# Longer stretches of other matmuls around each batch sum of a stick-breaking attention, and through its last ticks

## The chip, the cores and the metric

The kernel runs on one Trainium2 chip, on 8 cores. Each core computes one of the 8 batch elements, and the cores exchange nothing. The metric is the device time of the slowest core in microseconds (us).

## What is computed

This is one block of a streaming encoder, cut here to what matters for the change (4096 tokens of width 1024, 8 heads of 64, 8 gating groups of 64):

```
h = rmsnorm(x) * g ;  q, k, v, z_a, u, v_b, z_b, g_a, g_b = split(h @ w_in)     # 1024 x 5632
# stick-breaking attention, for each head and each query t, over keys s < t:
z = q @ k.T / 8
log_w = log_sigmoid(z) + (sum over later keys s' < t of log_sigmoid(-z))
o_t = sum_s exp(log_w) * v_s ;   y_a = o * silu(z_a)
y_b = gelu(u) * (spatial mix of layernorm(gelu(v_b))) * silu(z_b)
out = rmsnorm(x + (sigmoid(g_a) * (y_a @ w_up_a) + sigmoid(g_b) * (y_b @ w_up_b)) @ w_out)
```

## The kernel before, in words

**Two streams on TensorE.** The attention is one stream. It is cut into 576 units, a unit being 128 keys by 512 queries for two heads. A unit's scores ("z", `pe_z`, lines 885 and 889) go into one of two PSUM tiles `lp`. ScalarE takes the sigmoid of them into a ring of 28 slots in SBUF (`act_sig`, line 1080). VectorE multiplies each slot into a running product inside its sum block (`dve_pr`, line 1403). The other stream is everything else: 648 "fills", each of which uses one of three PSUM banks `ps` in turn. A fill is a projection of the input (lines 780 and 783), a transpose (763), a difference of v (790, 792), and then, for each of the 8 token tiles, gelu inputs (812, 818), gates "ga" and "gb" (825), the spatial mix "s" (832), up-projections "pa" and "pb" (848) and the output projection "o" (858). Fill number f needs the bank of fill f-3 emptied. `by_act` says which fills ScalarE empties ("v", "u", "ga", "gb", some of the input projections), VectorE empties the others. A fill of 4096 columns is eight matmuls of 512 columns, and TensorE issues it in two pieces of four.

**The sums.** Units are collected in 43 batches, with 76 sum blocks of 4 to 16 units. When the last scores of a batch have been through ScalarE and VectorE, ScalarE loads another function table and takes the logarithm of each block's product (`act_ln`, line 1090). TensorE sums the logarithms over keys (`pe_c`, line 899: one pair of matmuls for the block itself and one pair for each earlier block of the same chain), and ScalarE exponentiates the result (`act_x`, line 1096). Then it loads the sigmoid's table again for the next scores. VectorE scales four slots at a time by the exponential (`dve_x`, line 1411), and TensorE multiplies them with the differences of v into an output bank (`pe_o`, line 917, eight matmuls for a group of four units). The sum needs the same two tiles `lp` as the scores. Sixteen batches, those of the second half of a long chain, have one sum, whose line 899 has two pairs for earlier blocks ahead of the pair for its own. The others have two sums (the first three batches four).

**The order.** A list `ENT` of 652 ticks holds the scores and sums in the order in which TensorE and ScalarE go through them. `PE_TO[r]` says up to how many columns of fills TensorE shall have issued by tick r, and `DO_TO[r]` up to which fill the other engines shall have emptied. Between sums both follow a line through fixed points (`ideal`). Around the sums of a batch `sums_plan` writes the entries of `PE_TO`: AHEAD columns after the batch's last scores and ahead of its first sum, BETWEEN columns between sums, BEHIND columns after the last sum and ahead of the next scores. `reach` cuts each of these where a fill would need a bank that isn't planned to be free. Behind these entries `PE_TO` catches up with the line, so that a few ticks after the sums the same fills have been issued, whatever the three numbers are. Up to two fills (`NEARLY`) are in `EARLY`: VectorE empties them right behind the last product, ahead of the logarithm's end, so that their banks come free. They have to end inside the columns planned around the sums.

**The last ticks.** Ticks 652 to 656 have no scores or sums. In tick 652 VectorE has the last four groups to scale (140 to 143), and TensorE has the output group 139; in tick 655 TensorE has the output groups 140 to 143; in tick 656 VectorE finishes the last chain, which the first "pa" of the last token tile waits for. Gates of the last token tile ("ga" and "gb" from channel block 2 on) are held for the end, and their results go to ring slots. In TensorE's program (`pe_main`) the call `along.to(pe_to(r + 1))` stands under `if r < NTK`, so that from tick 652 on no fill is issued until all output groups are; then `along.to(TOTAL)` issues all that is left. SyncE's program, which loads weights and inputs, calls `along.to(pe_to(r))` in every tick up to the last. Its loads wait for the fill that last used the buffer (`t_f`).

Of the kernel before, what the change touches and what calls it, by code (L numbers as in the profile page):

```python
# [22 lines left out]
def build_nc(S):  # L23
# [344 lines left out]

    AHEAD, BETWEEN, BEHIND, PSTEP, DSTEP, NEARLY, SLACK = 4200, 600, 2100, 7000, 20000, 2, 1
    EARLY, EARLY_AT = set(), {}
    PE_TO, DO_TO = [PACE[0][1]], [PACE[0][1]]

# [86 lines left out]
    def pe_to(r):  # L461
        return PE_TO[min(r, LAST_TICK)]
# [282 lines left out]
    def pe_setup(e):  # L745
        e.wait_ge(g_wsb, 1)
        for g in range(8):
            fc, gg = g // 2, g % 2
            ins = e.matmul(OB[gg * 64:(gg + 1) * 64, fc * 128:(fc + 1) * 128], lhsT=nOnes[:, 0:64],
                           rhs=wsT3[:, g, :], start=True, stop=True)  # L750
        ins.then_inc(t_rsum, 1)
# [123 lines left out]
    def pe_z(e, k):  # L875
        s, i = UNITS[k]
        ch, base, G, k0, b, r0, _ = SBS[s]
        qt, p = chains[ch]
        ps = pe_slot(e, TICK["z", k])
        diag = base == 512 * qt  # L880
        if k == 0 or SBS[UNITS[k - 1][0]][0] != ch:
            e.wait_ge(d_q[ch % 4], 16 * (ch // 4 + 1))
            emptied(e, "mm", qt, 7)
        for hh in range(2):
            ins = e.matmul(ps[:, hh * 512:(hh + 1) * 512], lhsT=kT[HP[hh], p, base + i:base + 128 * G:G],  # L885
                           rhs=qb[ch % 4][HP[hh], :], start=True, stop=not diag)
        if diag:
            for hh in range(2):
                ins = e.matmul(ps[:, hh * 512:(hh + 1) * 512], lhsT=ident, rhs=NEGM[:, 3 - i:515 - i],  # L889
                               start=False, stop=True)  # L890
        ins.then_inc(t_z, 1)

    def pe_c(e, s):
        first = SBS[s][6]
        ps = pe_slot(e, TICK["c", s])
        for j in range(first, s + 1):
            e.wait_ge(a_ln, j + 1)
            for hh in range(2):
                ins = e.matmul(ps[:, hh * 512:(hh + 1) * 512], lhsT=nLater if j == s else nOnes,  # L899
                               rhs=Lb[j % 3][:, hh * 512:(hh + 1) * 512], start=(j == first), stop=(j == s))  # L900
        ins.then_inc(t_c, 1)

    def pe_o(e, g):
        e.wait_ge(v_x, g + 1)
        for k in range(4 * g, 4 * g + 4):
            s, i = UNITS[k]
            ch, base, G, k0, b, r0, first_sb = SBS[s]
            if k == U0[b]:
                e.wait_ge(d_dv[b % 2], 16 * sum(len(SB_OF[i]) for i in range(b % 2, b + 1, 2)))
            first = k == SBS[first_sb][3]  # L910
            if first:
                if ch == 0:
                    e.wait_ge(v_negb, 4)
                else:
                    e.wait_ge(v_y, ch)
            for hh in range(2):
                ins = e.matmul(OB[HP[hh], :], lhsT=dvb[b % 2][:, r0 + i, hh * 64:(hh + 1) * 64],  # L917
                               rhs=ring[:, k % NRING, hh * 512:(hh + 1) * 512], start=first, stop=(k == CH_END[ch]))
        ins.then_inc(t_o, 1)

    def pe_main(e):
        along = Along(pe_fill(e))
        along.to(PACE[0][1])
        pe_setup(e)
        for r in range(LAST_TICK):
            for g in O_AT.get(r, []):
                pe_o(e, g)
            if r < NTK:
                kind, x = ENT[r]
                if kind == "z":  # L930
                    pe_z(e, x)
                else:
                    pe_c(e, x)
                along.to(pe_to(r + 1))
        along.to(TOTAL)


# [561 lines left out]
    with nc.Block() as block:  # L1499
        @block.sync  # L1500
        def _(e):
            sp_main(e)

        @block.tensor
        def _(e):
            pe_main(e)

        @block.scalar
        def _(e):
            act_main(e)  # L1510

        @block.vector
        def _(e):
            dve_main(e)

        @block.gpsimd
        def _(e):
            pool_main(e)
# [54 lines left out]
```

## Time and profile before

| | us |
|---|---|
| time of the kernel, median of 3 runs | 1782.92 (1782.49 to 1782.97) |
| span of the profiled execution, slowest core (core 0) | 1782.0 |
| spans of the eight cores | 1768.6 to 1782.0 |
| TensorE busy, of the span | 1483.2 (83%) |
| VectorE, ScalarE busy | 1211.3, 1158.1 |
| chain that ended last: TensorE, VectorE, "issue", ScalarE, DMA | 52%, 15%, 14%, 11%, 6% |

The first number is what the change is timed by. The span is one execution under the profiler; the profiled execution has no other time of its own than this span and the 0.9 us by which the median of the runs stands above it. Busy TensorE includes the modelled ends of its matmuls, so it isn't a share of its peak. An engine's idle time counts only where it is on the chain that ended last.

### The profile page before, as it was taken

What the parts mean: (1) busy time and instruction counts of PE and PEld (TensorE: products, weight loads), DVE (VectorE), ACT (ScalarE), POOL (GpSimd) and SP (SyncE); (2) the same over time, 40 slices, a digit from 0 to 9 for tenths busy, and PEclk for the clock granted to TensorE, in tenths of its full rate; (3) what the DMA queues carried; (4) which work ended last, traced back from release to release, by engine and by line L of the source; (5) the groups of instructions that cost most, each with busy time, mean ns of one, the idle gap of its engine ahead of it and who ended that gap; (6) DMA issues with size and microseconds to landing.
All of it is one profiled execution on the core that took longest, in us unless ns stands there. A gap on an engine that the chain in (4) does not pass through costs nothing.

```text
span 1782.0 us, 26461 instructions; the slowest of 8 cores (1768.6 to 1782.0 us)
## 1 busy us (share of the span) xinstructions
PE 1483.2 (83%) x7287; PEld 555.4 (31%) x7287; DVE 1211.3 (68%) x1676; ACT 1158.1 (65%) x1420; POOL 164.9 (9%) x164
## 2 busy tenths in 40 slices
PE   2668888988988798989889888888988897899786
PEld 1323333333332333333233323322333332233233
DVE  1323555767767866966877686678778667867955
ACT  1234777678788577866866676585667567677731
POOL 2101110210000000200200110010001002000101
PEclk9889999999999999999999999998999899999989
DMA  9579565653723335424443532343353233335324
GB/s 183 170 116 164 130 136 107 140 112 85 144 79 101 116 117 169 144 87 130 143 136 107 191 111 89 125 142 113 125 183 125 86 131 139 117 108 197 113 107 142
DMA packets 123804, 229.84 MB, mean 129 GB/s; under 512 B 49808, under 2 KB 88080, under 8 KB 116496
## 3 DMA queue, kind: packets, MB, share of 16 engines
q1 hardware_dynamic: 80448, 195.66, 34.1%
q0 software_dynamic: 43216, 32.51, 11.0%
q8 instruction: 64, 1.05, 0.2%
q14 instruction: 76, 0.62, 0.1%
HBM read 202.05 MB, written 53.35 MB: 143 GB/s over the span
## 4 chain that ended last, share of the span: by engine, by line
PE 52%; DVE 15%; issue 14%; ACT 11%; DMA 6%; DVEq 1%; POOL 0%; ACTq 0%; SPq 0%; POOLq 0%
PE ps L825 9%; PE ps L780 8%; PE lp L885 8%; PE ps L917 6%; PE ps L848 5%; PE ps L858 4%; PE lp L889 3%; DVE ring L1403 3%; PE lp L899 3%; ACT L L1090 3%; ACT L1090 3%; DVE ring L1411 3%; ACT ring L1080 2%; PE ps L783 2%; PE ps L812 2%
## 5 line engine op out<-in xcount | busy, mean ns | idle before, releaser
L1080 ACT ACTIVATE ring<-lp 128x1024 f16<-128x1024 f32 x576 | 585.1, 1026 | 418.8 <-PE lp L885 252.4
L1403 DVE TENSOR_TENSOR ring<-ring 128x1024 f16<-128x1024 f16 x500 | 343.5, 687 | 157.5 <-ACT ring L1080 148.0
L1411 DVE TENSOR_TENSOR ring<-ring,X 128x4096 f16<-128x4096 f16 x144 | 328.9, 2286 | 81.8 <-ACT X L1096 81.5
L885 PE MATMUL lp<-q,kT 64*128 64x512 bf16 x1152 | 253.1, 436 | 34.4 <-ACT ring L1080 16.7
L825 PE MATMUL ps<-U 128*128 128x512 bf16 x1024 | 257.0, 387 | 7.3 <-DVE U L1207 3.9
L780 PE MATMUL ps<-U 128*128 128x512 bf16 x768 | 192.0, 391 | 13.6 <-DVE U L1264 8.8
L917 PE MATMUL ps<-ring,dvb 128*64 128x512 f16 x1152 | 161.4, 404 | 26.1 <-DVE ring L1411 25.8
L885 PEld LDWEIGHTS lp<-q,kT 64*128 64x128 bf16 x1152 | 78.5, 132 | 276.0 <-issue 274.5
L848 PE MATMUL ps<-U 128*128 128x512 bf16 x512 | 132.0, 392 | 15.6 <-DVE U L1338 10.8
L818 PE MATMUL ps<-U 128*128 128x512 bf16 x512 | 136.5, 405 | 6.3 <-ACT U L1056 3.9
L899 PE MATMUL lp<-L,cstb 128*128 128x512 f16 x272 | 80.3, 409 | 72.2 <-ACT L L1090 71.9
L858 PE MATMUL ps<-U 128*128 128x512 bf16 x512 | 126.8, 386 | 8.3 <-DVE U L1382 7.6
L825 PEld LDWEIGHTS ps<-U 128*128 128x128 bf16 x1024 | 91.3, 99 | 133.6 <-issue 46.0
L780 PEld LDWEIGHTS ps<-U 128*128 128x128 bf16 x768 | 71.4, 100 | 107.0 <-issue 37.4
L1487 POOL TENSOR_TENSOR st<-st,nh 128x1 f32<-128x1 f32 x32 | 21.4, 668 | 860.5 <-DVE st L1386 860.3
L1311 DVE TENSOR_TENSOR U<-ps,U 128x512 f16<-128x512 f32 x116 | 79.0, 684 | 29.0 <-PE ps L848 27.9
L917 PEld LDWEIGHTS ps<-ring,dvb 128*64 128x64 f16 x1152 | 57.0, 113 | 121.4 <-issue 95.1
L1096 ACT ACTIVATE X<-lp 128x1024 f16<-128x1024 f32 x76 | 76.7, 1016 | 27.1 <-PE lp L899 27.0
L1090 ACT ACTIVATE L<-ring,tiny 128x1024 f16<-128x1024 f16 x76 | 84.2, 1142 | 0.5
L812 PE MATMUL ps<-U 128*128 128x512 bf16 x256 | 68.5, 406 | 17.8 <-DVE U L1316 11.1
L889 PE MATMUL lp<-cstb 128*128 128x512 bf16 x256 | 79.2, 391 | 0.0
L1483 POOL TENSOR_TENSOR st<-st,nh 128x16 f32<-128x16 f32 x16 | 58.8, 3672 | 214.0 <-DVE st L1359 214.0
(98 smaller groups left out, 1504.3 us busy)
## 6 DMA issues: line engine op xcount, KB each, us to landing
U<-w_s SPq DMA_DIRECT2D x64, 768.0 KB, 4.8
U<-w_s SPq DMA_DIRECT2D x42, 1024.0 KB, 7.0
U<-x SPq DMA_DIRECT2D x60, 512.0 KB, 7.0
out<-U POOLq DMA_DIRECT2D x32, 512.0 KB, 3.7
hT_s<-U SPq DMA_DIRECT2D x8, 1024.0 KB, 6.3
U<-hT_s SPq DMA_DIRECT2D x8, 1024.0 KB, 8.5
dvb<-dv_s SPq DMA_DIRECT2D x20, 256.0 KB, 5.8
dvb<-dv_s SPq DMA_DIRECT2D x36, 128.0 KB, 4.0
```

Of the source, the lines that this page charges most:

```text
L780: ins = e.matmul(ps, lhsT=W1[:, c, col:col + 128], rhs=hT1[t % 2][:, c, :], start=(c == 0), stop=(c == 7))
L818: ins = e.matmul(ps, lhsT=w[:, c, m * 128:(m + 1) * 128], rhs=hT3[:, c, :], start=(c == 0), stop=(c == 7))
L825: ins = e.matmul(ps, lhsT=w[:, o + c * 128:o + (c + 1) * 128], rhs=hT3[:, c, :], start=(c == 0), stop=(c == 7))
L848: ins = e.matmul(ps, lhsT=w[:, o + c * 128:o + (c + 1) * 128], rhs=(ya3 if kind == "pa" else gs3)[:, c, :], start=(c == 0), stop=(c == 3))
L858: ins = e.matmul(ps, lhsT=mT3[:, c, b * 128:(b + 1) * 128], rhs=w[:, c, :], start=(c == 0), stop=(c == 7))
L885: ins = e.matmul(ps[:, hh * 512:(hh + 1) * 512], lhsT=kT[HP[hh], p, base + i:base + 128 * G:G], rhs=qb[ch % 4][HP[hh], :], start=True, sto ...
L899: ins = e.matmul(ps[:, hh * 512:(hh + 1) * 512], lhsT=nLater if j == s else nOnes, rhs=Lb[j % 3][:, hh * 512:(hh + 1) * 512], start=(j == ...
L917: ins = e.matmul(OB[HP[hh], :], lhsT=dvb[b % 2][:, r0 + i, hh * 64:(hh + 1) * 64], rhs=ring[:, k % NRING, hh * 512:(hh + 1) * 512], start= ...
L1080: e.activation(out=ring[:, k % NRING, :], in_=ZP[TICK["z", k] % 2], func=AF.Sigmoid, scale=-0.125).then_inc(a_sig, 1)
L1090: e.activation(out=Lb[s % 3], in_=ring[:, kl % NRING, :], func=AF.Ln, bias=tiny).then_inc(a_ln, 1)
L1403: e.tensor_tensor(out=ring[:, k % NRING, :], in0=ring[:, (k - 1) % NRING, :], in1=ring[:, k % NRING, :], op=ALU.mult).then_inc(v_pr, 1)
L1411: e.tensor_tensor(out=ring[:, k:k + 4, :], in0=ring[:, k:k + 4, :], in1=Xb[s % 4].unsqueeze(1).to_broadcast([128, 4, 1024]), op=ALU.mult). ...
```

## The change

Three numbers of the plan change, and one line of TensorE's program moves out of the `if`. AHEAD goes from 4200 to 8200 columns, BETWEEN from 600 to 1100, BEHIND from 2100 to 3100. The call that issues fills up to the plan's entry is made in the ticks behind the last scores and sums too. ScalarE's, VectorE's, GpSimd's and SyncE's programs keep their text; where they read `PE_TO`, `DO_TO` or `EARLY` they get the new plan.

```diff
-    AHEAD, BETWEEN, BEHIND, PSTEP, DSTEP, NEARLY, SLACK = 4200, 600, 2100, 7000, 20000, 2, 1
+    AHEAD, BETWEEN, BEHIND, PSTEP, DSTEP, NEARLY, SLACK = 8200, 1100, 3100, 7000, 20000, 2, 1
...
                 if kind == "z":
                     pe_z(e, x)
                 else:
                     pe_c(e, x)
-                along.to(pe_to(r + 1))
+            along.to(pe_to(r + 1))
         along.to(TOTAL)
```

## Rows read from the trace of the kernel before

**Rows 1.** The page: span, and busy time of each engine.

```profile
span 1782.0 us, 26461 instructions; the slowest of 8 cores (1768.6 to 1782.0 us)
PE 1483.2 (83%) x7287; PEld 555.4 (31%) x7287; DVE 1211.3 (68%) x1676; ACT 1158.1 (65%) x1420; POOL 164.9 (9%) x164
```

**Rows 2.** Waits of TensorE: engine, line, waited for, total us, times, longest us.

```profile
PE lp L899 <- ACT L L1090: 71.9, 42, 3.0
```

**Rows 3.** Timeline of TensorE around two batches' sums: start us, us, what.

```profile
957.38 1.90 PE L825 MATMUL ps<-U 128*128 128x512 bf16 x8
961.24 1.63 PE L899 MATMUL lp<-L,cstb 128*128 128x512 f16 x6 [1.96 <-ACT L L1090]
962.71 1.02 PE L825 MATMUL ps<-U 128*128 128x512 bf16 x4
963.66 0.43 PE L885 MATMUL lp<-q,kT 64*128 64x512 bf16 x2
...
967.81 1.02 PE L825 MATMUL ps<-U 128*128 128x512 bf16 x4 [0.65 <-ACT U L1019]
...
1028.43 2.05 PE L899 MATMUL lp<-L,cstb 128*128 128x512 f16 x6 [2.54 <-ACT L L1090]
```

**Rows 4.** Timeline of ScalarE around the first of these batches' sums.

```profile
958.65 1.28 ACT L1090 ACT_TABLE_LOAD   x1
959.95 2.19 ACT L1090 ACTIVATE L<-ring,tiny 128x1024 f16<-128x1024 f16 x2
962.04 2.00 ACT L1096 ACTIVATE X<-lp 128x1024 f16<-128x1024 f32 x2
964.24 1.28 ACT L1080 ACT_TABLE_LOAD   x1 [0.19 <-PE lp L885]
965.53 1.02 ACT L1080 ACTIVATE ring<-lp 128x1024 f16<-128x1024 f32 x1
...
966.97 0.59 ACT L1019 ACTIVATE U<-ps 128x512 f16<-128x512 f32 x1
```

**Rows 5.** Timeline of TensorE around a batch's only sum.

```profile
989.21 1.90 PE L858 MATMUL ps<-U 128*128 128x512 bf16 x8
990.94 1.03 PE L899 MATMUL lp<-L,cstb 128*128 128x512 f16 x4
993.06 0.59 PE L899 MATMUL lp<-L,cstb 128*128 128x512 f16 x2 [1.09 <-ACT L L1090]
```

**Rows 6.** Timeline of ScalarE where a piece of fill stands between two sums.

```profile
1428.33 1.00 ACT L1096 ACTIVATE X<-lp 128x1024 f16<-128x1024 f32 x1
1430.00 1.02 ACT L1096 ACTIVATE X<-lp 128x1024 f16<-128x1024 f32 x1 [0.67 <-PE lp L899]
```

**Rows 7.** Timeline of TensorE from the last sum to the end.

```profile
1714.69 0.59 PE L899 MATMUL lp<-L,cstb 128*128 128x512 f16 x2 [2.07 <-ACT L L1090]
...
1716.84 1.92 PE L917 MATMUL ps<-ring,dvb 128*64 128x512 f16 x8
1719.17 1.05 PE L917 MATMUL ps<-ring,dvb 128*64 128x512 f16 x8 [0.42 <-DVE ring L1411]
...
1725.67 1.92 PE L917 MATMUL ps<-ring,dvb 128*64 128x512 f16 x8 [1.15 <-DVE ring L1411]
1727.52 12.91 PE L825 MATMUL ps<-U 128*128 128x512 bf16 x56
1740.27 13.98 PE L848 MATMUL ps<-U 128*128 128x512 bf16 x64
```

**Rows 8.** Timeline of VectorE in the same stretch.

```profile
1716.63 8.90 DVE L1411 TENSOR_TENSOR ring<-ring,X 128x4096 f16<-128x4096 f16 x4 [4.66 <-ACT X L1096]
```

**Rows 9.** Stretches, core 0: us, busy PE, PEld, DVE, ACT, POOL; then granted clock, DMA share, GB/s.

```profile
961.00:965.00 4.00, 3.75 (x17) 1.48 (x18) 2.14 (x2) 3.81 (x5) 0.00 (x0) 1.00 0.16 56
...
1028.00:1032.00 4.00, 3.57 (x10) 1.06 (x10) 3.90 (x6) 3.25 (x4) 0.00 (x0) 0.64 0.00 0
...
1716.50:1727.50 11.00, 7.24 (x41) 2.51 (x40) 8.90 (x4) 2.34 (x3) 0.00 (x0) 0.81 0.00 0
```

## The prediction

> **What bounds the kernel now.** I read the page first. TensorE is busy for 1483.2 of 1782.0 us, and neither VectorE nor ScalarE is near it [rows 1], so TensorE's order sets the pace wherever nobody stops it. The view of waits says who stops it. The largest entry is the sums' wait for the logarithm: 71.9 us in 42 stops, 1.71 us each [rows 2]. It is this wait that the change aims at, so the question is not whether 71.9 us of idle time can be filled, but how much of it is given back a few microseconds later. Then I read three timelines: a batch with two sums, a batch with one, and the end of the kernel.
>
> In the two-sum batch the last scores start at 957.02. TensorE does eight matmuls of fills from 957.38 and then stands for 1.96 us until 961.24 [rows 3]. The sum can't be earlier, whatever TensorE does: ScalarE loads the table at 958.65 and starts the logarithms at 959.95 [rows 4]. ScalarE is seamless from there: logarithms until 962.14, exponentials until 964.04, then 0.19 us of waiting for the next scores, the table load at 964.24, the sigmoid at 965.53, and at 966.97 the emptying of a gate's bank [rows 4]. For that bank TensorE stops again, 0.65 us, until 967.81 [rows 3]. So behind this sum the pace is ScalarE's, not TensorE's.
>
> **The plan, worked out.** I went through the planner's rules with both sets of numbers. The price of a piece of four matmuls is a quarter of 16 matmuls: 64 take 13.98 us [rows 7], so a matmul is 0.218 us and a piece 0.87 us. Ahead of the first sum 34 of the 43 batches get exactly two pieces more (1.74 us). Three batches change nothing there, six change by less or by small matmuls. Ticks later `PE_TO` is the same in both plans, so no work is added; it is only done earlier. The fills in `EARLY` go from 67 to 74, so VectorE empties seven more banks ahead of time and ScalarE seven fewer.
>
> **Term 1, the stall ahead of a sum.** In the two-sum batch eight more matmuls end about 1.74 us later, inside the stall of 1.96 us [rows 3]. The sum is on time, and TensorE is 1.74 us ahead in its fills behind it. In a one-sum batch there is less room, because two pairs for earlier blocks stand between the fills and the wait [rows 5]: these four start at 990.94 and take 0.87 us, so the block's own pair could go at 991.81 and goes at 993.06, 1.25 us later. With 1.74 us more fills it comes 1.74 - 1.25 = 0.49 us late. TensorE is 1.25 us ahead, but everything that hangs on the sum is 0.49 us behind.
>
> On ScalarE's rules for a table load there is something to weigh. The row shows 1.28 us for the load, and the logarithm starts 0.02 us behind it [rows 4]. The Trainium skill (ScalarE: Activation LUTs, What ACT_TABLE_LOAD costs) adds a drain of about 1.38 us to every switch of the table. By that the sum would be ready 1.38 us later, no fill of the new plan could make it late, and the 0.49 us above would be nothing. The row has no such gap, so the trace doesn't agree here, and I keep the 0.49 us.
>
> **Term 2, what follows.** I laid both plans beside the trace for all 43 batches and looked for the next place at which TensorE really stands (for a bank, for a sigmoid or for scaled slots). In 28 it comes within 20 us of the batch's last scores, as at 967.81. There the gain is gone: TensorE only comes earlier to the same release. In about ten batches nothing stops it until its lead is worth something; with the smallest margin met on the way each keeps 0.4 to 1.3 us, some 8 us together (in two of them by one more early emptied gate).
>
> **Term 3, sums and scores that come later.** (a) Ten one-sum batches have the 0.49 us: 4.9 us. (b) In six two-sum batches BETWEEN now lets a piece in between the two sums where none was. What that does is seen where the kernel before already has one: the second exponential starts 0.67 us after the first ended [rows 6], where rows 4 have the two without a gap. 6 x 0.67 = 4.0 us. (c) In seven batches BEHIND lets a second piece in ahead of the next scores. ScalarE waits 0.19 us for those already [rows 4], so the piece comes in full: 7 x 0.87 = 6.1 us. Together 15.0 us if ScalarE or VectorE sets the pace behind each of them, nothing if it does at none. I take about half, 8 us. Terms 2 and 3 cancel; bounds of the two together: 15.0 us worse, and better by what the main rival below gives.
>
> **Term 4, the end of the kernel.** This is the surest gain. From 1716.63 VectorE scales four slot groups in 8.90 us [rows 8], and TensorE has nothing but the output groups that wait for them: four stops, the first of 0.42 and the last of 1.15 us, from 1716.84 to 1727.52 for five groups, of which an undisturbed one takes 1.05 us [rows 7]; with the 2.07 us ahead of the last sum's own pair [rows 7] TensorE has at least 1.57 + 2.07 = 3.6 us of shown idle time, and with the two stops between them (left out of the rows) 5.8 us. In the new plan seven pieces (28 matmuls) stand between output groups 139 and 140, and two more have been done around the last sum, 36 matmuls or 7.85 us. Group 139 ends at 1718.76 [rows 7]; 28 matmuls more end at 1724.9. Four output groups of 1.05 us, by then all scaled but the last at 1725.5, end at 1729.1, against 1727.5 before. Gain 7.85 - 1.55 = 6.3 us. What runs behind is TensorE's alone (56 and 64 matmuls without a stop [rows 7]), so the gain arrives at the end; banks are emptied at 0.6 us for 1.74 us of fills, and SyncE already follows the plan in these ticks. Bounds: 2 us if a bank or a weight load stops the new fills, and 7.9 us if all 5.8 us come back and what the low clock of this stretch costs (0.81 over 11 us [rows 9], so 0.19 x 11 = 2.1 us of work lost to the lower level of 1.2 GHz).
>
> **The sum.** 1782.0 in the profile, which stands 0.9 us under the median; against the median 1782.9 - 6.3 = 1776.6, and about 1 us for what the clock gives back in the last ticks and around sums (at most 2.1 us in the last ticks alone): 1775.6.
>
> **Rivals.**
> (R1) The fill of the stalls really pays. If each of the 34 batches kept 1.25 us it would be 42.5 us, and with term 4 the time 1734. For it: TensorE holds over half of the chain that ended last. Against: the second stop in rows 3, which the two pieces don't move. There is a mechanism that would help it. Around the sum at 1028 the granted clock was 0.64 over 4 us after TensorE had stood 2.54 us, while at 961 it was 1.00 after a stop of 1.96 [rows 9, 3]; a dip to 1.2 GHz like this loses about 0.36 x 4 = 1.4 us of TensorE's work, and were there one at every third sum, that would be 20 us. The Trainium skill (TensorE: Matmul & The Clock Gate, Part 1) has activity release the throttle, so that filled stalls keep the clock up; by this rule the dips at the sums would go. But the lead is kept only where nobody stops TensorE next, and the stop that follows is longer by what was filled, so dips move rather than go. A halfway case, 15 us kept, gives 1761.6. Chance of 1734 to 1766 together: 0.14.
> (R2) Slower: ScalarE's chain behind the sums decides. All 15.0 us of term 3 count and none of the 8 us of term 2: 1782.9 - 6.3 + 15.0 = 1791.6. It decides from the point at which over 9.9 us of the 15.0 are on the path, as then term 4 is outweighed by more than 3.6 us. For: ScalarE is seamless in rows 4. Against: behind the one-sum batches a part of them meets no stop, so their 0.49 us is swallowed by TensorE's own work. Chance 0.12.
> (R3) No change to be measured, 1782: the body loses what the end gains, or a load stops the new fills of the last ticks. Chance 0.20.
> (R4) The plan's numbers do nothing, because pieces of 2048 columns and `reach` cut them. Excluded by the worked plan: 34 batches move.
>
> **How the numbers follow.** My case, 1770 to 1779, has 0.54; R1 0.14, R2 0.12, R3 0.20. A measurement here tells 0.2% (3.6 us) from no change. Faster 0.54 + 0.14 = 0.68, with R1's low end left out of the range; same 0.20; slower 0.12. The range reaches to R1's halfway case and to most of R2: 1758 to 1788.
>
> **What would show it.** In the profile after: the entry L899 <- L1090 falls from 71.9 to under 20 us, but waits of fills and scores for ScalarE and VectorE rise by 35 us or more (term 2); the second exponential and the table load come 0.5 to 0.9 us later in the batches of term 3; line 917's waits lose about 4 us at the end, and from the last sum to the end it takes 6 to 7 us less (term 4). It would be wrong if the waits of fills stay as they are (R1), or if the last ticks show a stop for a bank.

## The result, and the profile after

The changed kernel takes 1803.76 us (median of 4 runs, 1797.31 to 1807.61) against 1782.95 (4 runs, 1782.49 to 1785.19) of the kernel before: a ratio of 1.0115, 95% interval 1.0091 to 1.0140. It is slower by 20.8 us, where 1775.6 was forecast and 1788 was the end of the range. In some executions of any of these kernels one die's cores show a lower granted clock and the time is longer; the times below are medians over the others. Two lines of its page, of the slowest core, answer to [rows 1]:

```profile
span 1799.2 us, 26340 instructions; the slowest of 8 cores (1786.2 to 1799.2 us)
PE 1472.4 (82%) x7150; PEld 561.4 (31%) x7287; DVE 1215.6 (68%) x1682; ACT 1156.0 (64%) x1418; POOL 165.8 (9%) x164
```

The other engines' busy time hardly moved, and the six instructions more on VectorE and two fewer on ScalarE go with the seven banks that are now emptied early. TensorE's busy time and count can't be compared (137 of its matmul records are missing on this core; the weight loads are 7287 as before). So TensorE's rows are compared on core 0, whose records are complete in both traces; ScalarE's records are complete on all eight cores. The view of waits of TensorE, after (engine, line, waited for: total us, times, longest):

```profile
PE lp L885 <- ACT ring L1080: 45.3, 32, 4.6
...
PE ps L917 <- DVE ring L1411: 22.3, 15, 3.0
PE ps L832 <- DVE U L1376: 20.1, 7, 6.2
PE lp L899 <- ACT L L1090: 17.9, 25, 2.8
```

The wait of the sums is filled as planned, from 71.9 us [rows 2] to 17.9. Before, the first and third of these entries were 16.7 and 11.9 us: they grew by 28.6 and 8.2. The third is no wait for a bank: line 832 is the spatial mix, and line 1376 the layer norm of VectorE that it reads. On this view alone the change looks like a trade of 54.0 us for 36.8, and nothing in it says 20 us slower. The other side is in ScalarE's waits. First those of the kernel before:

```profile
ACT X L1096 <- PE lp L899: 27.0, 31, 2.3
...
ACT L1080 <- PE lp L885: 9.5, 31, 1.3
```

and those after:

```profile
ACT X L1096 <- PE lp L899: 45.6, 33, 3.9
...
ACT L1080 <- PE lp L885: 12.3, 28, 1.3
```

ScalarE now waits 18.6 us longer for the sums, and the longest single wait went from 2.3 to 3.9 us. The sums come late.

**Where they come late.** Batch 22 has one sum. Timeline of TensorE on core 0, after (start us, us, what; in brackets idle time and what ended it):

```profile
934.11 0.44 PE L885 MATMUL lp<-q,kT 64*128 64x512 bf16 x2
934.48 1.90 PE L848 MATMUL ps<-U 128*128 128x512 bf16 x8
937.37 1.89 PE L825 MATMUL ps<-U 128*128 128x512 bf16 x8 [1.00 <-DVE U L1300]
939.09 1.46 PE L899 MATMUL lp<-L,cstb 128*128 128x512 f16 x6
940.39 1.89 PE L825 MATMUL ps<-U 128*128 128x512 bf16 x8
942.21 0.66 PE L885 MATMUL lp<-q,kT 64*128 64x512 bf16 x4
```

ScalarE in the same stretch, after:

```profile
937.04 1.15 ACT L1090 ACTIVATE L<-ring,tiny 128x1024 f16<-128x1024 f16 x1
940.70 1.02 ACT L1096 ACTIVATE X<-lp 128x1024 f16<-128x1024 f32 x1 [2.52 <-PE lp L899]
942.79 1.28 ACT L1080 ACT_TABLE_LOAD   x1 [1.06 <-PE lp L885]
944.08 1.02 ACT L1080 ACTIVATE ring<-lp 128x1024 f16<-128x1024 f32 x1
```

VectorE, after:

```profile
935.83 0.69 DVE L1403 TENSOR_TENSOR ring<-ring 128x1024 f16<-128x1024 f16 x1 [3.66 <-ACT ring L1080]
936.44 0.68 DVE L1300 CAST U<-ps 128x512 f16<-128x512 f32 x1
```

The eight matmuls of line 825 at 937.37 are the added ones. Their bank is one of those that VectorE empties early (in the plan of before as well, where they stand behind the sum and needn't wait for it), and VectorE does so only behind the last product of the batch, which is line 1403: the CAST ends at 937.12, 3.0 us after the last scores started. TensorE stands 1.00 us for it and then needs 1.72 us for the pieces, so line 899 starts at 939.09, where the logarithms have been ready since 938.19 (937.04 + 1.15), and the two pairs for earlier blocks still stand ahead of the block's own. The same batch in the kernel before, TensorE:

```profile
930.18 1.03 PE L899 MATMUL lp<-L,cstb 128*128 128x512 f16 x4
932.29 0.59 PE L899 MATMUL lp<-L,cstb 128*128 128x512 f16 x2 [1.09 <-ACT L L1090]
```

and ScalarE:

```profile
933.04 1.02 ACT L1096 ACTIVATE X<-lp 128x1024 f16<-128x1024 f32 x1 [0.89 <-PE lp L899]
934.26 1.28 ACT L1080 ACT_TABLE_LOAD   x1 [0.20 <-PE lp L885]
```

Counted from the start of the batch's last sigmoid (928.66 before, 934.70 after) the exponential starts at 4.38 and 6.00, 1.62 us later, and the table load at 5.60 and 8.09, 2.49 us later: to the late sum comes a second piece of BEHIND (0.87 us) ahead of the scores at 942.21. The load comes only when the wait for the scores has ended, so late scores delay load and sigmoid together.

The worst case is between two sums. Batch 11, TensorE, after:

```profile
588.43 0.60 PE L899 MATMUL lp<-L,cstb 128*128 128x512 f16 x2
591.22 1.02 PE L825 MATMUL ps<-U 128*128 128x512 bf16 x4 [2.19 <-DVE U L1296]
592.08 1.03 PE L899 MATMUL lp<-L,cstb 128*128 128x512 f16 x4
```

and before:

```profile
592.01 1.60 PE L899 MATMUL lp<-L,cstb 128*128 128x512 f16 x6
593.44 1.02 PE L825 MATMUL ps<-U 128*128 128x512 bf16 x4
594.40 0.44 PE L885 MATMUL lp<-q,kT 64*128 64x512 bf16 x2
595.45 1.89 PE L825 MATMUL ps<-U 128*128 128x512 bf16 x8 [0.61 <-DVE U L1296]
```

The wait for line 1296's bank is in both. Before it stands behind the sums and the next scores and costs 0.61 us of TensorE's fills; after, it stands ahead of the second sum. With the piece itself (0.86 us) and the 0.65 us by which the first sum is late already, the second comes 3.7 us late.

Not every stop ahead of a sum is for a bank. Batch 26, TensorE, after:

```profile
1078.95 0.41 PE L832 MATMUL ps<-wsb,U 128*64 128x128 bf16 x8 [1.61 <-DVE U L1376]
1080.26 0.41 PE L832 MATMUL ps<-wsb,U 128*64 128x128 bf16 x8 [0.89 <-DVE U L1300]
```

Here two of the added pieces are spatial mix. The first waits 1.61 us for the layer norm, the second 0.89 us for a bank, and the sum is 3.05 us late.

**The count.** In all batches but the last I took the times of the last sum's own pair, of its exponential and of the next sigmoids from the batch's last sigmoid, after less before, and added them up. On core 0 the pair is late by 20.0 us, the next sigmoid by 20.2, the seventh by 19.4. Over the eight cores the last exponential is late by 18.3 to 27.4 us (median 23.2) and the next sigmoid by 19.7 to 30.9 (median 26.8). TensorE's idle time at the sums fell by 51.5 us on core 0, and its idle time on fills between a batch's last scores and its last sum rose by 13.5 us. All its idle time together didn't fall: 284.9 us before, 289.5 after, and the stops of over 3 us went from 13 to 17. The last scores of the kernel come 11 us later on core 0, 23.5 us on the median of the eight cores.

**The end.** TensorE's timeline, after, answers to [rows 7]:

```profile
1725.74 0.59 PE L899 MATMUL lp<-L,cstb 128*128 128x512 f16 x2 [0.34 <-ACT L L1090]
1726.17 1.02 PE L825 MATMUL ps<-U 128*128 128x512 bf16 x4
1727.12 1.05 PE L917 MATMUL ps<-ring,dvb 128*64 128x512 f16 x8
1729.67 6.20 PE L825 MATMUL ps<-U 128*128 128x512 bf16 x28 [1.49 <-ACT ring L1019]
1735.80 3.64 PE L917 MATMUL ps<-ring,dvb 128*64 128x512 f16 x32
```

The 28 matmuls stand where they were planned, and the four output groups behind them run without a stop in 3.64 us. From the last sigmoid to the end it takes 64.6 us (median of the cores) against 70.8: 6.2 us less.

### The profile page after: what moved, and what is told of

Same layout as the page of the kernel before. It is cut to its first block, busy times and chain, and to the rows that moved or that the text cites. A ratio compares the mean times of both kernels' runs of the same rounds, so it can differ in the third digit from the quotient of the medians.

```text
span 1799.2 us, 26340 instructions; the slowest of 8 cores (1786.2 to 1799.2 us)
## 1 busy us (share of the span) xinstructions
PE 1472.4 (82%) x7150; PEld 561.4 (31%) x7287; DVE 1215.6 (68%) x1682; ACT 1156.0 (64%) x1418; POOL 165.8 (9%) x164
## 4 chain that ended last, share of the span: by engine, by line
PE 52%; issue 15%; DVE 14%; ACT 11%; DMA 6%; DVEq 1%; POOL 0%; ACTq 0%; SPq 0%; POOLq 0%
PE ps L825 10%; PE ps L780 8%; PE lp L885 7%; PE ps L917 6%; PE ps L848 5%; PE ps L858 4%; ACT ring L1080 3%; PE lp L889 3%; DVE ring L1403 3%; PE lp L899 3%; PE ps L812 2%; PE ps L783 2%; ACT L L1090 1%; DVE ring L1411 1%; DMA U<-w_in 1%
## 5 line engine op out<-in xcount | busy, mean ns | idle before, releaser
L825 PE MATMUL ps<-U 128*128 128x512 bf16 x995 | 253.1, 389 | 21.7 <-ACT U L1019 5.4
L780 PE MATMUL ps<-U 128*128 128x512 bf16 x745 | 189.2, 394 | 16.8 <-DVE U L1264 8.5
L848 PE MATMUL ps<-U 128*128 128x512 bf16 x489 | 130.3, 397 | 25.9 <-DVE U L1338 9.6
L818 PE MATMUL ps<-U 128*128 128x512 bf16 x494 | 133.6, 405 | 9.6 <-ACT U L1056 3.7
L858 PE MATMUL ps<-U 128*128 128x512 bf16 x498 | 124.0, 386 | 11.9 <-DVE U L1382 8.7
L899 PE MATMUL lp<-L,cstb 128*128 128x512 f16 x272 | 73.7, 390 | 18.7 <-ACT L L1090 17.7
L812 PE MATMUL ps<-U 128*128 128x512 bf16 x248 | 68.5, 418 | 20.0 <-DVE U L1316 10.6
```

The costliest lines, as they stand in the source:

```text
L780: ins = e.matmul(ps, lhsT=W1[:, c, col:col + 128], rhs=hT1[t % 2][:, c, :], start=(c == 0), stop=(c == 7))
L818: ins = e.matmul(ps, lhsT=w[:, c, m * 128:(m + 1) * 128], rhs=hT3[:, c, :], start=(c == 0), stop=(c == 7))
L825: ins = e.matmul(ps, lhsT=w[:, o + c * 128:o + (c + 1) * 128], rhs=hT3[:, c, :], start=(c == 0), stop=(c == 7))
L848: ins = e.matmul(ps, lhsT=w[:, o + c * 128:o + (c + 1) * 128], rhs=(ya3 if kind == "pa" else gs3)[:, c, :], start=(c == 0), stop=(c == 3))
L858: ins = e.matmul(ps, lhsT=mT3[:, c, b * 128:(b + 1) * 128], rhs=w[:, c, :], start=(c == 0), stop=(c == 7))
```

## The experiments

All edits are to the kernel before. "The moved call" is the change's own edit of TensorE's program. Two theories stood against each other. **S**: what is paid for is how late the sums and the next scores come, since ScalarE's chain (logarithm, exponential, table load, sigmoid) is the path behind a sum; leads in the fills are worth something only where nothing came late. **C**: the price is that of the longer stops behind the sums and of TensorE's lower clock. C has this for it. The granted clock by dies, before:

```profile
die 0 (median of its cores): 1778.7 us, clock 0.944
die 1 (median of its cores): 1776.6 us, clock 0.944
```

and after:

```profile
die 0 (median of its cores): 1793.2 us, clock 0.939
die 1 (median of its cores): 1792.1 us, clock 0.938
```

The mean of the eight cores went from 0.944 to 0.938, so at a span of 1777 and 1793 us (means) the time at the lower of the two levels (1.2 and 2.4 GHz, 0.5 and 1 in the records) went from 2 x 0.056 x 1777 = 199 to 2 x 0.062 x 1793 = 222 us, and at half speed that is up to 11 us of TensorE's work. So C expects the price where stalls ahead of sums are filled, and none where they aren't.

**The two halves of the change.** First only the moved call, measured twice:

```diff
-                along.to(pe_to(r + 1))
+            along.to(pe_to(r + 1))
```

> The numbers of before with only the call moved out of the if. Both theories: the last ticks alone change. From the last sum to the end the changed kernel was 7.7 us shorter than before in its trace (24.9 us behind at the last scores, 17.2 us at the end), so 1782.9 - 7.7 = 1775, ratio 0.9957; from the start to the last scores nothing changes.

1777.94 and 1778.43 us, which are too few for a ratio.

> The moved call alone, once more, as its first runs were disturbed: 1775 to 1778 (ratio 0.996 to 0.9975).

The second measurement: 1776.4 us, ratio 0.9973 (0.9957 to 0.9989), 4.8 us faster. From the last sigmoid to the end it takes 65.9 us (median of the cores), 4.9 less. So term 4 is real, and most of it needs none of the three numbers.

The numbers ahead alone, with the moved call:

```diff
-    AHEAD, BETWEEN, BEHIND, ... = 4200, 600, 2100, ...
+    AHEAD, BETWEEN, BEHIND, ... = 8200, 600, 2100, ...
```

> AHEAD 8200 alone, BETWEEN and BEHIND as before, call moved. Theory S (sums come late, and ScalarE's chain behind them carries the pace): the sums' lateness in the changed kernel that comes from AHEAD is about 18 us (0.47 us at eight or so one-sum batches, 1.4 to 3 us at some eight batches where the added piece has to wait for a bank, 1.7 and 1.4 us where small fills and an output group stand ahead of the sum), so about 1775 + 17 = 1792. Theory C (TensorE's clock or the missing work behind the sums costs the time, however late the sums are) says the same 1795 to 1800 as for the whole change, since 80 of about 90 moved pieces are AHEAD's. My forecast's term 2 (leads are kept) would give 1768.

1795.05 us (1790.99 to 1797.07), ratio 1.0066 (1.0047 to 1.0085). Two entries of waits on core 0, TensorE for ScalarE's logarithms and for its sigmoids:

```profile
PE lp L885 <- ACT ring L1080: 36.0, 31, 4.6
...
PE lp L899 <- ACT L L1090: 19.0, 24, 2.8
```

This half fills the whole stall, and by itself costs (1.0066 - 0.9973) x 1783 = 16.6 us against the moved call. The last exponentials come 15.7 to 24.4 us later in all. Both theories allow this result: its clock fell to 0.938 as well.

The numbers between and behind alone:

```diff
-    AHEAD, BETWEEN, BEHIND, ... = 4200, 600, 2100, ...
+    AHEAD, BETWEEN, BEHIND, ... = 4200, 1100, 3100, ...
```

> BETWEEN 1100 and BEHIND 3100 alone, AHEAD as before, call moved. The plan then has a new piece between two sums in eight two-sum batches and a new piece ahead of the next scores in some fifteen batches. Theory S: 8 x 0.68 + 15 x 0.87 = 18 us at most, with banks free there: 1785 to 1793. Theory C: no stall is filled ahead of the sums, so the clock stays as in before: 1775.

1793.0 us (1792.07 to 1793.57), ratio 1.0056 (1.0038 to 1.0074), so 14.8 us against the moved call, with the sums' wait untouched (68.9 us on core 0). The next sigmoids come 12.8 to 21.6 us later in all (median 17.6). The clock by dies:

```profile
die 0 (median of its cores): 1782.4 us, clock 0.943
die 1 (median of its cores): 1780.9 us, clock 0.943
```

C had 1775 here and misses: no stall ahead of a sum is filled, the clock is within 0.001 of that of before, and the price is there.

All three numbers without the moved call:

```diff
-    AHEAD, BETWEEN, BEHIND, ... = 4200, 600, 2100, ...
+    AHEAD, BETWEEN, BEHIND, ... = 8200, 1100, 3100, ...
```

> The three new numbers with the call left where it was. Both theories: the changed kernel plus what the moved call gains, 1801 to 1805 + 7.7 = 1809 to 1812. If the gain of the moved call depends on the numbers (36 matmuls done ahead in place of 28), it differs from this by up to 1.7 us.

1806.55 us (1805.04 to 1810.52), ratio 1.0137 (1.0119 to 1.0154). The intervals of this and of the change overlap, so the moved call's worth isn't settled by these two; the tail of 69.7 us against 64.6 says 5 us. The two parts don't add up: 16.6 + 14.8 = 31.4 us of numbers where this run has 24.4 over the kernel before. They needn't, since `reach` cuts by the same banks. In the plan of the numbers between and behind alone, 17 batches get one piece more behind their last sum; in the changed kernel, whose banks are used up ahead of the sum, eight do and eight others lose one.

**What a piece behind a sum costs.**

```diff
-    AHEAD, BETWEEN, BEHIND, ... = 4200, 600, 2100, ...
+    AHEAD, BETWEEN, BEHIND, ... = 4200, 600, 4100, ...
```

> Call moved, BEHIND 4100 in place of 2100, the rest as before: at 37 batches one more piece (0.87 us, 43.5 pieces in all) stands between the last sum and the next scores, and nothing is filled ahead of a sum. Theory S: the next scores, and ScalarE's table load that waits for them, come 0.87 us late at 37 places; the run with BETWEEN and BEHIND kept about half of such lateness, so 16 to 32 us over the moved call alone: 1791 to 1807. Theory C: no stop is lengthened, 1775 to 1779.

1802.4 us (1801.52 to 1807.2), ratio 1.0110 (1.0074 to 1.0147): 24 us against the moved call, with AHEAD as before. ScalarE's wait with the table load, core 0 (9.5 us before):

```profile
ACT L1080 <- PE lp L885: 41.4, 34, 2.7
```

and ScalarE in the batch of [rows 4]:

```profile
977.99 2.01 ACT L1096 ACTIVATE X<-lp 128x1024 f16<-128x1024 f32 x2
981.06 1.28 ACT L1080 ACT_TABLE_LOAD   x1 [1.06 <-PE lp L885]
```

The wait there was 0.19 us and is 1.06, longer by 0.87: one piece, in full. Next sigmoids come 30 to 36 us later in all (median 33.0), the seventh 21 to 28 (23.9), the last scores 24.7 us (median). So of a lateness at the next sigmoid about 0.7 reaches the end, and all that is left of it at the seventh, where I had taken half. C had 1775 to 1779 and misses again, with the clock close to that of before:

```profile
die 0 (median of its cores): 1793.8 us, clock 0.945
die 1 (median of its cores): 1799.2 us, clock 0.941
```

**Is it the filled stall or the late sum?** AHEAD 8200 only in 22 batches whose first sum is on time in the changed kernel (`LATE_OK`), 4200 elsewhere, with the moved call:

```diff
+    LATE_OK = {SB_OF[b][0] for b in (0, 1, 2, 4, 6, 7, 8, 9, 10, 15, 21, 23, 25, 27, 29, 31, 33, 35, 37, 39, 41, 42)}
...
-        for step in [AHEAD] + [BETWEEN] * (m - 1) + [BEHIND]:
+        for step in [8200 if ENT[r][1] in LATE_OK else AHEAD] + [BETWEEN] * (m - 1) + [BEHIND]:
```

> Call moved, and AHEAD 8200 only at 22 batches, those whose sums came on time in the changed kernel's trace (within 0.1 us, or earlier); AHEAD 4200 at the other 21, BETWEEN and BEHIND as before. So TensorE gets its two pieces of lead at half of the sums, and no sum is late. Theory S: lateness is all that costs, and a lead is worth little: the same as the moved call alone, 1773 to 1777. Theory C (the stop goes behind the sum, joins the next one there, and the longer stop brings TensorE's low clock; low-clock time rose by 18 to 23 us in both kernels with AHEAD 8200): half of its price stays, 1779 to 1783. My forecast's term 2 would give 8 us less than the moved call alone, 1768.

1770.12 us (1765.92 to 1773.21), ratio 0.9920 (0.9896 to 0.9944): 14.3 us faster than before, 9.5 of them over the moved call. Its waits on core 0 (an added line shifts its line numbers by one):

```profile
PE lp L900 <- ACT L L1091: 33.8, 38, 2.8
PE lp L886 <- ACT ring L1081: 32.3, 26, 4.6
...
ACT X L1097 <- PE lp L900: 23.5, 30, 1.3
```

More than half of the stall is filled here, and the wait of the scores for sigmoids is nearly doubled (16.7 before). By the prediction's second sign the gain would be given back, and yet the kernel is faster. ScalarE's wait for the sums, 45.6 us in the changed kernel, is 23.5 and shorter than before (27.0). So neither a filled stall nor the longer stop behind it costs more than the lead gives. Both theories miss here, as S had 1773 to 1777 and C 1779 to 1783. Leads are worth more than S has them, and part of their worth is on ScalarE's chain: the next sigmoids come 4.2 to 10.9 us earlier in all than before, the seventh 7.6 (median). Batch 29 shows how. The piece between its two sums, before (behind a stop of 2.95 us for the logarithm) and here (behind 0.60 us):

```profile
1180.64 1.91 PE L818 MATMUL ps<-U 128*128 128x512 bf16 x4
```

```profile
1180.82 1.02 PE L819 MATMUL ps<-U 128*128 128x512 bf16 x4
```

The granted clock was 0.66 over 1179 to 1184 us before and is 1.00 over 1180 to 1184 here, and the second exponential comes 1.37 us earlier after the batch's last sigmoid. The cores' mean clock over the whole kernel is 0.942.

Then AHEAD 8200 everywhere, but columns over 4200 only where the bank is free without an early emptying (three quarters of the added pieces stay), with the moved call:

```diff
-        if f >= 3 and f - 3 >= old and FILLS[f - 3] not in EARLY:
+        if f >= 3 and f - 3 >= old and not (early and FILLS[f - 3] in EARLY):
...
-    def reach(done, old, c0, c1):
+    def reach(done, old, c0, c1, early=True):
...
+            if len(to) == 1:
+                first = reach(done, done, to[-1], min(to[-1] + 4200, PACE[-1][1]))
+                to.append(max(first, reach(done, done, to[-1], min(to[-1] + step, PACE[-1][1]), False)))
+                continue
```

> As the run with AHEAD 8200 alone, but the columns over 4200 ahead of a sum are planned only where their bank is free without the early emptying, so that no added piece waits for a bank ahead of a sum: 59 added pieces in place of 80. Theory S: of the 22 us of lateness some 10 to 12 us go, and with them 6 to 12 us of the run's time: against 1792 to 1795 for AHEAD alone it takes 1782 to 1788. Theory C: three quarters of the added pieces stay, so three quarters of the price: 1788 to 1791.

1787 us, ratio 1.0022 (1.0006 to 1.0038), against 1.0066 with those pieces: 7.8 us better. TensorE's idle time on fills ahead of the sums rises by only 3.4 to 8.8 us (by core; 13.5 in the changed kernel on core 0), and the last exponentials are late by 3.5 to 14.3 us in all (15.7 to 24.4 with those pieces). So the pieces that need a bank emptied early account for about half of the price of AHEAD. This takes out the pieces together with their waits, and the plan puts some of them between or behind the sums, so the wait by itself isn't priced.

**One piece or two in the one-sum batches.** The same as `LATE_OK` above, and in eight one-sum batches (12, 14, 16, 20, 24, 36, 38, 40) one added piece (6200 columns) in the first kernel, two (8200) in the second:

```diff
+    ONE = {SB_OF[b][0] for b in (12, 14, 16, 20, 24, 36, 38, 40)}
...
+        for step in [8200 if ENT[r][1] in LATE_OK else 6200 if ENT[r][1] in ONE else AHEAD] + [BETWEEN] * (m - 1) + [BEHIND]:
```

> The kernel with leads where the sums stay on time (AHEAD 8200 at 22 batches), and one more piece ahead of the sum at eight one-sum batches (AHEAD 6200 at 12, 14, 16, 20, 24, 36, 38, 40). A one-sum batch has 1.25 us of room ahead of the block's own pair, and the piece takes 0.87 us, so no sum is late. Theory S: the same or better by up to 8 x 0.87 = 7 us, as in two-sum batches, where 22 leads of 1.74 us gave 8 us: a fifth of a lead, so 1 to 2 us: 1767 to 1770.

> The same with two more pieces at those eight batches (AHEAD 8200), as the change has it. The block's own pair is then 0.49 us late at each, and TensorE has twice the lead. Theory S: worse than with one piece by up to 8 x 0.49 = 4 us: 1769 to 1773. If leads are worth more than lateness costs here, it is faster than with one piece.

1768.71 us (1765.29 to 1769.53), ratio 0.9919 (0.9906 to 0.9932), and 1772.95 (1771.95 to 1773.17), ratio 0.9945 (0.9932 to 0.9957): every run of the first is faster than every run of the second. On core 5 the eight sums' exponentials are later by 0.1 us in all with one piece and by 5.0 us with two; on six of the eight cores it is at most 0.1 and 4.0 to 5.0. Some 4 to 5 us of lateness go with 4.2 us of time, though TensorE's lead is twice as large. One piece on time in those batches gives next to nothing over 1770.12. The first of these is the fastest kernel of the study, together with the one on time in 22 batches.

**BETWEEN 0.** With the moved call, and then on top of the fastest kernel:

```diff
-    AHEAD, BETWEEN, BEHIND, ... = 4200, 600, 2100, ...
+    AHEAD, BETWEEN, BEHIND, ... = 4200, 0, 2100, ...
```

> Call moved, BETWEEN 0 in place of 600: the piece that stands between two sums in nine batches goes behind them. Theory S: the second exponential comes 0.67 us earlier at nine places: 3 to 6 us under the moved call alone, 1769 to 1773. Theory C: as the moved call alone, 1775 to 1777.

> The kernel with one more piece at the eight one-sum batches, and BETWEEN 0: no piece between two sums, which takes it from nine batches. The run that did this alone showed the last exponentials 5 to 6 us earlier in all, and at most 3 us of time. 1764 to 1770.

0.9977 (0.9955 to 0.9998) against 0.9973 of the moved call, and 0.9926 (0.9913 to 0.9940) against 0.9919. Last exponentials come 6.2 us earlier than before in the first and 6.4 in the second (medians; the moved call alone has none, the fastest kernel 2.7), and no time is gained. S as I had put it misses here: an earlier last exponential is not worth what a later one costs. The traces show where it goes. In the first kernel 2.3 of the 6.2 us are left at the next sigmoid and 1.3 at the seventh (medians; moved call alone: none). What the piece delays, which is now done behind the sums, I haven't followed.

## Why the prediction was wrong

**Term 1 failed.** Its first half held: the stall was filled, and in batches like that of [rows 3] the sum is on time. The step that failed is "eight more matmuls end about 1.74 us later, inside the stall", carried from two batches to 34. It prices a piece by its matmuls alone, and takes for all what holds in the batch of [rows 3]. On core 0 the sums of batches 3, 5, 11, 13, 17, 18, 22, 26, 30 and 34 are late by 1.73, 1.35, 3.73, 0.66, 0.63, 1.63, 1.63, 3.05, 1.53 and 1.44 us, 17.4 us together; my sum had 0.49 for the one-sum ones, 0.67 for batch 11 and nothing for the rest. Three things make them late:

- A bank that VectorE empties only behind the batch's last product: 1.06, 0.99, 1.00 and 2.26 us of standing in batches 13, 18, 22 and 34, and 2.19 between the sums of batch 11. These banks were emptied early before too, but no piece ahead of the sum needed them. So the seven banks more that the prediction counts, without a price, are not the point: of these ten batches only 26 and 30 have one of them.
- The layer norm, for the spatial mix: 1.61 us in batch 26 (0.89 for a bank besides) and 1.40 in batch 30.
- The pieces alone, in batches 3, 5 and 17. Their sums had no stall of 1.96 us ahead, as small fills, an output group or a stop that both kernels have stand there. Batch 22, too, would be 0.6 us late without its wait.

**Term 2, half right.** Leads are lost at the next stop, as the wait of the scores shows, which grew from 16.7 to 45.3 us. The 8 us that were to be kept are near what the kernel with sums on time has over the moved call (9.5), but that is close by luck in part: it has leads in 22 batches, where I had about ten. In the changed kernel they can't be told from what is lost: the condition, that the sum is on time, was missing from the step.

**Term 3, right in its places, wrong in its share.** (a) Eight one-sum batches are late by 0.47 to 0.66 us (0.49 forecast), (b) four middle pieces delay the second sum by 0.53 to 0.69 (six by 0.67), (c) five pieces behind delay the next scores by 0.86 (seven by 0.87). The half that I took has no ground in the runs: 4 to 5 us of (a) went with 4.2 us of time, and a piece behind in nearly every batch cost 24 us for 33.0 of lateness at the next sigmoid and 23.9 at the seventh (medians).

**Term 4, right in its size.** 6.2 us by the tails' medians (6.3 forecast), 4.9 of it by the moved call alone. That it is so close is luck in part. The stop for a bank, named as a sign of being wrong, was met: 1.49 us ahead of the 28 matmuls, which the sum doesn't have. On the other side the four output groups took 3.64 us where it has 4.2.

**The sum with measured terms.** 1782.9 - 6.2 + 26.8 (next sigmoids, median of the cores) = 1803.5, where 1803.8 was measured; by single cores (19.7 to 30.9) it would be 1796.4 to 1807.6. It takes all of the lateness as paid, and it is one execution, so the agreement is better than the method. Against the forecast it is 18.8 us more for late sums and scores (26.8 in place of 8), 8 us for term 2 and 1 for the clock.

**The rivals.** R2 had the right path, ScalarE's chain behind the sums, and 15.0 us of lateness on it where 20 to 31 came. R1 falls with the direction; the part of it that has leads pay holds in the kernels with sums on time. The signs named in the prediction nearly all came (17.9 us at the sums, 36.8 more in two entries of scores and fills, 6.2 less at the end), and yet it was wrong, as none of them looked at whether the first sum itself was late. The figure that shows this, ScalarE's wait for the sum, I hadn't named.

**The clock.** The mean clock fell from 0.944 to 0.938 while the sums' wait fell by 54.0 us, so the prediction's 1 us of gain didn't come. The Trainium skill (TensorE: Matmul & The Clock Gate, Part 1) has activity release the throttle. Where a stall was filled, the trace agrees: between the first sum of a batch and the next sigmoid the lower level of 1.2 GHz held 27.2 us in all before and 7.1 us after (medians of the cores). But from there to the seventh sigmoid, where the stops now are, it grew from 90.6 to 135.1 us. This is what the prediction held against R1, that dips move rather than go; they grew besides, as TensorE's idle time didn't fall. The lateness, though, doesn't grow in that stretch (26.8 us at the next sigmoid, 24.3 at the seventh, medians).

How much of the 20.8 us does the clock carry? The runs with pieces behind the sums have the price without the fall: clock 0.944 (mean of the cores, 201 us at the lower level) at 14.8 us over the moved call, and 0.943 (206 us) at 24. The moved call alone has 190 and 196 us in its two traces, so that is at most 8 us of TensorE's work. And the fastest kernel has 0.941 (208 us). As an estimate: per us of lateness at the next sigmoid (medians) these two pay 14.8 / 17.6 = 0.84 and 24 / 33.0 = 0.73 us, and the two with AHEAD 8200 everywhere and the lower clock 16.6 / 17.6 = 0.94 and 25.6 / 26.8 = 0.96. If the difference is the clock's, it has 3 to 6 us of the changed kernel's 25.6 over the moved call. The pieces stand in different places in these kernels, so this isn't shown; 11 us is the bound if the lower level costs the same everywhere. Also open is why an earlier last exponential is used up before the seventh sigmoid.

## What to carry to other kernels

Work that fills a stall of an in-order engine is free only if it ends, its own waits included, before the stall's release. So look up for each added piece which buffer and which input it needs and when they are ready, and give each place the amount that fits instead of one number for all: against the moved call alone, more columns ahead of the sum made this kernel 9.5 us faster in 22 batches, and 16.6 us slower when given to all. To judge such a change, look not at how the filled wait shrinks but at how long the consumer behind it waits.

## What the runs showed of the hardware

A filled stall keeps the clock up behind it, and the stop that it lengthens elsewhere takes it down there (27.2 to 7.1 us at the lower level, and 90.6 to 135.1, as told above). Beside it: the second table load of a batch's sums stands behind the wait for the scores (1.06 us idle, then 1.28 us at 942.79, then the sigmoid at 944.08). So the load didn't hide in that wait, and late scores delay both. All 86 table loads on core 0, before and after, take 1.28 us, and the next function starts 0.01 us behind them.
